# A gate tile ahead of the inversion, an earlier order of small work, and turned sample-state products in a hybrid decoder step

### Which function is being tuned?

```python
P = xn @ p['w_in']
...
# prompt, one chunk: a triangular system with unit diagonal
sol = lax.linalg.triangular_solve(A, rhs, left_side=True, lower=True, unit_diagonal=True)
...
def dn_step(S, inp):                       # the 8 sample tokens, 4 heads, S is 128 x 128
    q, k, v, g, beta = inp
    S = S * jnp.exp(g)[..., None, None]
    kv = jnp.einsum('bhkv,bhk->bhv', S, k)
    delta = (v - kv) * beta[..., None]
    S = S + k[..., :, None] * delta[..., None, :]
    return S, jnp.einsum('bhkv,bhk->bhv', S, q)
...
ga = jax.nn.sigmoid(P[..., O_GATE:O_GATE + D_MODEL])
gb = jax.nn.sigmoid(P[..., O_GATE + D_MODEL:])
m = ga * (o_dn @ p['w_up_dn']) + gb * (o_rw @ p['w_up_rw'])
out = m @ p['w_out']
```

### What does the change do?

Three things are done together.

1. The early part. The small projection (beta and alpha, 128x8 operands) is issued in pieces behind the "kr" tiles instead of as one block behind "wag"; two "q" tiles are moved ahead of the transposes for the shift output; ScalarE's evacuation and tap of tile 5 of the convolution move behind the square root, the exponentials and the gate decays, and VectorE's taps of q are split around the reciprocal that follows this root.
2. The sample states. A state S (128x128) was the stationary operand and k and q of one token the two moving columns. Now GpSimd writes k and q of each head and token into a zeroed 128x16 block (its columns b and 8 + b), this block is the stationary operand, S the moving one, and the eight tokens of a head accumulate in 16 rows of a bank. ScalarE copies the rows, TensorE turns them back with four small transposes behind the first up-projection tile, and VectorE reads them there. The transposes of the RWKV prompt state move from ahead of these products to behind the last transposes of the recurrence. The sample tokens' transposes and VectorE's sample branch move one tile later in the up-projection.
3. The fourteenth gate tile (tile 43) joins the fill; its sum stays in bank 7 through the inversion and is copied out by ScalarE after it. Its weights are loaded as a second 128-column piece, and the rest of that block becomes 256 columns wide instead of 384.

```diff
@@ -247,14 +247,17 @@
         place = {i[0]: i for i in items}
-        IN_PARTS = {"g1": 256, "g2": 256, "g3": 128}
+        IN_PARTS = {"g1": (256,), "g2": (256,), "g3": (128, 128)}
         landed, count = {}, [0, 0, 0]
...
             count[i[2]] += 1
-            landed[i[0], 0] = landed[i[0], 1] = i[2], 16 * count[i[2]]
-            if i[0] in IN_PARTS:
-                count[1] += 1
-                landed[i[0], 0] = 1, 16 * count[1]
+            rest, f = (i[2], 16 * count[i[2]]), 0
+            for n, part in enumerate(IN_PARTS.get(i[0], ())):
+                count[1 + n] += 1
+                while part > 0:
+                    landed[i[0], f] = 1 + n, 16 * count[1 + n]
+                    part, f = part - 128, f + 1
+            landed.update({(i[0], f): rest for f in range(f, 4)})
 
...
@@ -414,6 +417,7 @@
         st = view(E, 32, 128)
+        sdm, mvt = view(I1, 4, 128), view(I1 + 512, 4, 128)
         stok = view(G + 4 * NX, 2, 512)
@@ -617,6 +621,14 @@
 
+            pool.wait_ge(dn_u, NCH)
+            pool.wait_ge(qk_done, 1)
+            step(nc.gpsimd.memset(sdm, 0.0))
+            step.sync()
+            step(nc.gpsimd.tensor_copy(sdm[:, :, 0:120:17], sd[:, 0:4, :]))
+            nc.gpsimd.tensor_copy(sdm[:, :, 8:128:17], sd[:, 4:8, :]).then_inc(consts, 1)
+            step.sync()
+            pool.wait_ge(consts, 3)
             pool.wait_ge(rw_y, NCH)
@@ -664,6 +676,13 @@
 
+            def turn_products():
+
+                pe.wait_ge(mv_copied.sem, mv_copied.at(1))
+                for h in range(DH):
+                    ins = nc.tensor.transpose(psv(5, 128, 16, at=16 * h), mvt[0:16, h, :], ident[0:16, 0:16])
+                ins.then_inc(sdn_mv, 1)
+
             def turn_keys():
@@ -692,7 +711,9 @@
                     w = wslot[slot].rearrange("p k n -> p (k n)").rearrange("p (k n) -> p k n", k=4)
-                if n == 2:
+                if n == 1:
+                    turn_products()
+                if n == 3:
                     sample_tokens()
...
...
@@ -961,11 +982,11 @@
 
-                dve.wait_ge(sdn_mv, 1)
+                dve.wait_ge(sdn_mv, 2)
                 dve.wait_ge(gexp_done.sem, gexp_done.at(1))
-                p2 = psv(3, 128, 32, 2)
-                step(tt(s32[3], p2[:, :, 1], s32[0], ALU.mult))
-                step(tt(s32[4], p2[:, :, 0], s32[0], ALU.mult))
+                p2 = psv(5, 128, 4, 16)
+                step(tt(s48[3], p2[:, :, 8:16], s48[0], ALU.mult))
+                step(tt(s48[4], p2[:, :, 0:8], s48[0], ALU.mult))
                 step.sync()
@@ -1019,7 +1040,7 @@
                     tt(mm_[:, f, :], p, gates(8 + f), ALU.mult).then_inc(up_used, 1)
-                    if n == 3:
+                    if n == 4:
                         sample_branch()
...
@@ -1221,8 +1242,8 @@
 
-        def wait_w(eng, name, half=1):
-            signal, n = landed[name, half]
+        def wait_w(eng, name, f=3):
+            signal, n = landed[name, f]
             eng.wait_ge(w_landed[signal], n)
@@ -1235,7 +1256,7 @@
 
-        FILL = [(name, f) for name in ("g0", "g1", "g2") for f in range(4)] + [("g3", 0)]
+        FILL = [(name, f) for name in ("g0", "g1", "g2") for f in range(4)] + [("g3", 0), ("g3", 1)]
 
@@ -1283,17 +1304,19 @@
                     before = [i[0] for i in items if i[2] == slot][use - 1]
-                    part = IN_PARTS.get(name, 0)
-                    if part:
+                    part = 0
+                    for w, width_in in enumerate(IN_PARTS.get(name, ())):
+                        cut = slice(part, part + width_in)
+                        part += width_in
                         sp.wait_ge(freed[before][0], freed[before][1] - 4 + part // 128)
-                        sp.dma_start(wslot[slot][:, :, 0:part], src[:, :, 0:part]).then_inc(w_landed[1], 16)
+                        sp.dma_start(wslot[slot][:, :, cut], src[:, :, cut]).then_inc(w_landed[1 + w], 16)
                     if name == "g3":
...
                 elif name in IN_PARTS:
-                    part = IN_PARTS[name]
+                    part = sum(IN_PARTS[name])
                     dst, src = wslot[slot][:, :, part:512], src[:, :, part:512]
@@ -1435,6 +1458,16 @@
                     tile[0] += 1
+                    if name == "kr":
+                        small_projection(f)
+
+            def small_projection(c):
+
+                cols, n = (ccols(c), TC) if c < NCH else (slice(NP, NC), NS)
+                for k in range(KT):
+                    ins = mm(psv(4, n, 8, at=8 * c), xnT[:, k, cols], wba[:, k, :], start=k == 0, stop=k == KT - 1)
+                if c == NCH:
+                    ins.then_inc(ba_ready.sem, 1)
 
@@ -1451,19 +1484,14 @@
 
-            for c in range(NCH + 1):
-                cols, n = (ccols(c), TC) if c < NCH else (slice(NP, NC), NS)
-                for k in range(KT):
-                    ins = mm(psv(4, n, 8, at=8 * c), xnT[:, k, cols], wba[:, k, :], start=k == 0, stop=k == KT - 1)
-            ins.then_inc(ba_ready.sem, 1)
-
+            project("q", part=(0, 2))
             pe.wait_ge(ba_used.sem, ba_used.at(1))
...
                     ins.then_inc(shift_t.sem, 1)
-            project("q")
+            project("q", part=(2, 4))
 
@@ -1597,9 +1625,7 @@
                 name, f = FILL[tile[0] - 30]
-                slot = wait_w(pe, name, 0)
-                if f >= 2:
-                    wait_w(pe, name)
+                slot = wait_w(pe, name, f)
                 for k in range(first, last):
@@ -1718,10 +1744,7 @@
                     right_side(0).then_inc(rw_r, 1)
-                    gate_tile(1, 0)
                 else:
-                    if c == 1:
-                        pe.wait_ge(proj_used, 44)
                     pe.wait_ge(dn_s_done, c)
@@ -1740,7 +1763,7 @@
                 pe.wait_ge(rw_r_done, c + 1)
-                pe.wait_ge(proj_used, (43, 45, 46)[c])
+                pe.wait_ge(proj_used, (44, 45, 46)[c])
                 for h in range(RH):
@@ -1784,11 +1807,6 @@
             turn_rw(NCH - 2, 1)
-            pe.wait_ge(rw_s_done, NCH)
-            for f in range(4):
-                for s in range(2):
-                    ins = mm(psv(7, 64, 128, at=128 * f), s_rw_p[:, f, 64 * s:64 * s + 64], ident, start=s == 0, stop=s == 1)
-            ins.then_inc(pst_t, 1)
             pe.wait_ge(syt_ready, 1)
@@ -1796,12 +1814,20 @@
             pe.wait_ge(st_in, 64)
+            pe.wait_ge(consts, 3)
+            pe.wait_ge(dn_s_done, NCH)
             for h in range(DH):
                 for b in range(NS):
-                    ins = mm(psv(3, 128, 2, at=2 * (8 * h + b)), st[:, 8 * h + b, :], sd[:, h:h + 5:4, b])
+                    ins = mm(psv(3, 16, 128, at=128 * h), sdm[:, h, 16 * b:16 * b + 16], st[:, 8 * h + b, :],
+                             start=b == 0, stop=b == NS - 1)
             ins.then_inc(sdn_mv, 1)
...
             turn_rw(NCH - 1, 4)
+            pe.wait_ge(rw_s_done, NCH)
+            for f in range(4):
+                for s in range(2):
+                    ins = mm(psv(7, 64, 128, at=128 * f), s_rw_p[:, f, 64 * s:64 * s + 64], ident, start=s == 0, stop=s == 1)
+            ins.then_inc(pst_t, 1)
             pe_rest(pe, mm, project)
@@ -1885,9 +1911,8 @@
                 tap(f).then_inc(tap_q.sem, 1)
-            for f in (4, 5):
-                evacuate([pre[:, f, 3 + PAD:3 + NC]])
-                tap(f).then_inc(tap_ka.sem, 1)
+            evacuate([pre[:, 4, 3 + PAD:3 + NC]])
+            tap(4).then_inc(tap_ka.sem, 1)
             act.wait_ge(norm_ready.sem, norm_ready.at(1))
@@ -1898,7 +1923,7 @@
             fn(gout[0:TC], gout[0:TC], ACT.Exp).then_inc(gexp_done.sem, 1)
-            for f in (6, 7):
+            for f in (5, 6, 7):
                 evacuate([pre[:, f, 3 + PAD:3 + NC]])
@@ -1956,7 +1981,7 @@
             evacuate(zs[3:4], ACT.Silu, NX, banks=4)
-            for n in range(len(FILL)):
+            for n in range(len(FILL) - 1):
                 act.wait_ge(proj_ready, tile[0] + 1)
@@ -2018,11 +2043,10 @@
             act.wait_ge(strw_sent, 32)
+            gate_out(1, 7)
             for c in range(NCH):
...
                 fn(r_bufw[0:TC], psv(4, TC, 512)).then_inc(rw_r_done, 1)
-                if c == 0:
-                    gate_out(1, 0)
                 if c > 0:
@@ -2054,6 +2078,8 @@
             turned_rw(NCH - 1, 4)
+            act.wait_ge(sdn_mv, 1)
+            fn(mvt[0:16].rearrange("p h v -> p (h v)"), psv(3, 16, 512)).then_inc(mv_copied.sem, 1)
             act_rest(act, step, fn, evacuate)
@@ -2153,7 +2179,8 @@
                         if j == 0:
-                            dve.wait_ge(ready.sem, ready.at(n + 1))
+                            signal, at_ = ready[n]
+                            dve.wait_ge(signal.sem, signal.at(at_))
                         else:
@@ -2172,14 +2199,15 @@
             cc = cconvT.rearrange("p f (b j) -> p f b j", j=3)
-            taps(0, range(4), tap_q)
```

(21 more changed lines are left out.)

### What did one profiled run look like?

How to read it: one execution, slowest core, us unless ns; L and a number is a source line. 1 busy time by engine, 2 the same in 40 slices (tenths; PEclk the granted TensorE clock), 3 DMA queues, 4 the chain that set the end, 5 groups by cost and what they waited for, 6 DMA issues and landing times.

```text
span 1167.7 us, 11377 instructions
## 1 busy us (share of the span) xinstructions
PE 996.7 (85%) x3771; PEld 566.7 (49%) x3771; DVE 713.6 (61%) x1879; ACT 270.0 (23%) x643; POOL 518.8 (44%) x580
## 2 busy tenths in 40 slices
PE   6999998989999998997997777777777777777788
PEld 5886677879997554763442222222222222222221
DVE  1025763985363626994756766765776776676553
ACT  2146544015233012211112111111121111111111
POOL 2000100000000004667577677777767777777763
PEclk9999989989997998998999999999999999999999
DMA  8342022450353617999999999999999999999997
GB/s 283 108 150 73 1 75 54 129 175 2 73 190 115 205 47 270 405 365 368 410 409 401 408 408 409 404 410 406 409 397 400 410 408 410 408 408 408 392 371 277
DMA packets 120824, 334.26 MB, mean 286 GB/s; under 512 B 19103, under 2 KB 35330, under 8 KB 120502
## 3 DMA queue, kind: packets, MB, share of 16 engines
q0 software_dynamic: 76032, 276.86, 60.2%
q1 hardware_dynamic: 44602, 56.64, 15.0%
q10 hardware_dynamic: 132, 0.04, 0.0%
HBM read 326.99 MB, written 5.74 MB: 285 GB/s over the span
## 4 chain that ended last, share of the span: by engine, by line
PE 34%; DMA 27%; DVE 20%; POOL 11%; issue 5%; ACT 2%; SPq 0%; DVEq 0%; POOLq 0%; ACTq 0%
PE bank L1408 32%; DMA sb_all<-in_peer_u,idx 17%; POOL sb_all L586 11%; DMA sb_all<-in_peer_v,idx 9%; DVE sb_all L1126 5%; ACT sb_all L1812 2%; DVE sb_all L1104 1%; DVE sb_all L1102 1%; DVE sb_all L1106 1%; DVE sb_all L2297 1%; DVE sb_all L2294 1%; DMA sb_all<-in_w_in 1%; DVE key_i L1074 1%; DVE sb_all L1067 1%; DVE key_i L1068 1%
## 5 line engine op out<-in xcount | busy, mean ns | idle before, releaser
L1408 PE MATMUL bank<-sb_all 128*128 128x512 f32 (+15 forms) x3462 | 964.2, 430 | 148.0 <-DMA sb_all<-in_peer_v,idx 132.7
L1408 PEld LDWEIGHTS bank<-sb_all 128*128 128x128 f32 (+7 forms) x3462 | 537.5, 186 | 569.3 <-DMA sb_all<-in_peer_v,idx 315.9
L1126 DVE CUSTOM_DVE_ANT_0 sb_all<-sb_all,bank 128x1024 f32<-128x1024 f32 x264 | 314.5, 1220 | 185.3 <-DMA sb_all<-in_peer_u,idx 185.0
L586 POOL DMA_INDIRECT sb_all<-in_peer_u,idx x264 | 252.0, 955 | 217.8 <-DVE idx L1110 103.2
L586 POOL DMA_INDIRECT sb_all<-in_peer_v,idx x264 | 253.9, 962 | 88.6 <-issue 66.4
L1812 ACT ACTIVATE sb_all<-sb_all 128x128 f32<-128x128 f32 (+10 forms) x367 | 144.9, 420 | 557.6 <-PE bank L1408 368.1
L1812 ACT ACTIVATE sb_all<-bank 128x264 f32<-128x264 f32 (+16 forms) x183 | 82.8, 468 | 323.7 <-PE bank L1408 273.3
L621 POOL IOTA sb_all<- 128x54 f32 x1 | 0.2, 184 | 162.8 <-PE bank L1408 162.8
L1398 POOL MEMSET sb_all<- 128x3456 f32 x1 | 3.0, 2986 | 131.5 <-DVE sb_all L2208 131.5
L2091 DVE SCALAR_TENSOR_TENSOR sb_all<-sb_all 128x288 f32<-128x288 f32 x14 | 6.1, 516 | 63.1 <-ACT sb_all L1812 63.1
L1812 ACT ACT_TABLE_LOAD x22 | 28.2, 1283 | 7.5 <-DVE sb_all L2229 3.9
(11 more groups left out here) (231 smaller groups left out, 423.6 us busy)
## 6 DMA issues: line engine op xcount, KB each, us to landing
sb_all<-in_w_in SPq DMA_DIRECT2D x8, 2048.0 KB, 7.8
sb_all<-in_peer_wq SPq DMA_DIRECT2D x4, 2048.0 KB, 17.6
sb_all<-in_w_in SPq DMA_DIRECT2D x5, 1024.0 KB, 5.1
sb_all<-in_peer_u,idx POOLq DMA_INDIRECT x264, 10.8
sb_all<-in_peer_v,idx POOLq DMA_INDIRECT x264, 10.8
out<-sb_all SPq DMA_DIRECT2D x8, 512.0 KB, 4.0
sb_all<-in_w_out SPq DMA_DIRECT2D x2, 2048.0 KB, 8.1
sb_all<-in_x_prompt SPq DMA_DIRECT2D x4, 512.0 KB, 4.0
```

Of the source, the lines that this page charges most:

```text
L586: pool.indirect_dma_start(ring[at % 8], None, table[0], bass.IndirectOffsetOnAxis(ap=idx[:, c:c + 1], axis=0)).then_inc(landed[at % 8], 16)
L1126: v.tensor_tensor_reduce(uring[i % 8], uring[i % 8], x, 1.0, 0.0, ALU.mult, ALU.add, hdot[:, u % 2, j:j + 1]).then_inc(u_free, 1)
L1408: return nc.tensor.matmul(out, lhsT, rhs, start=start, stop=stop, **kw)
```

### How fast was the old version?

| what | before |
|---|---|
| median of 3 runs | 1171.31 us (1167.8 to 1172.44) |
| the profiled execution | 1169.43 us, span 1167.7 us |
| TensorE (PE) busy | 996.7 us, 85% of the span |
| VectorE (DVE) busy | 713.6 us, 61% |
| GpSimd (POOL) busy | 518.8 us, 44% |
| ScalarE (ACT) busy | 270.0 us, 23% |
| mean granted TensorE clock | 0.974 |

### Faster or slower?

New time over old: 0.9878, so faster.

The changed kernel took 1157.27 us (median of 4 runs, 1154.06 to 1158.51) against 1170.75 us (median of 4, 1167.8 to 1172.44): a ratio of 0.9878, with a 95% interval of 0.9861 to 0.9896. It is 13.5 us faster, inside the stated range; the forecast was 17.6 us.

The account below looks back on a forecast made before the run. TensorE was taken to set the pace nearly always up to 375 us. Gains of 4.6 + 6.2 + 7.8 = 18.6 us, less 1 us, gave 17.6 us and 1153.7 us, range 1147.5 to 1161.5 us.

Parts of the forecast that it names:

- first step: Early part: TensorE's 3.06 us wait for ScalarE goes, better order of small products and transposes adds 1.5 us; 4.6 us total.
- reason for the states: Sample states: 128 moving columns and 16-column loads cut 64 instructions from 188 to 113 ns each, 12.01 to 7.3 us.
- The tile, forecast at 6.2 us: Inversion: 3.7 us of tile work fits into waits and leaves the path, 2.5 us of clock returns; 6.2 us.
- The states, forecast at 7.8 us: Sample states: products 4.7 us less, up-projection 1.2 us, state transposes inside the 2.68 us wait 1.9 us; 7.8 us.
- Idle that reappears: Whole kernel: 1 us taken off the summed gain for the new copy and turn and for reappearing idle.
- The danger named for the other side: Extra weight piece delays inverse blocks, sixteen-column products stay at low clock, early wait only moves: about 1177 us; slower: 0.02.

### Why was the prediction right in its range and wrong in its first step and in its reason for the states?

**What made the kernel faster.** Two of the three parts did it: the fourteenth gate tile and the turned state products. With the tile alone the kernel took 0.9950 of the time before (0.9930 to 0.9970), 5.9 us less; with tile and states but without the early part 0.9905 (0.9881 to 0.9928), 11.1 us less; with all three 0.9878 (0.9861 to 0.9896), 14.3 us by the ratio and 13.5 by the medians. The profiled executions of the kernel before and of the changed one give 6.8 us to the tile, 6.2 us to the states and 0.2 us to the early part, 13.15 in all. Most of what the states gave is the clock: at the same clock a state product of either form costs the same, 111 or 112 ns at the full clock. The forecast was 17.6 us. Against it the traces lack 4.4 us of the early part and 1.6 of the states; the tile gave 0.6 more, and the 1 us taken off for new waits is already inside these figures.

**The early part, forecast at 4.6 us, gave 0.2 us between the two profiled executions, 1.7 us between the means of four and three traces, and 1.5 to 3.2 us in the times: this step was wrong.** It was reasoned that a wait of 3.06 us for ScalarE would go, since the work ahead of the awaited root was moved behind it, and that a better order of small work would add 1.5 us. The wait did go. But the same part put two q tiles ahead of the shift transposes, and ScalarE copies these transposes ahead of a row of functions with five table loads, 1.28 us each in the trace. It now waited 1.42 us for them, used up the 3.10 us that it had had to spare, and made TensorE wait 0.97 us for the low-rank products; behind that the granted clock was 0.65 and then 0.50 until 105 us, that is, mostly at 1.2 GHz. This wait with the low clock behind it stands in all three traces of kernels with this early part, so it is no chance of one execution. With only the transposes put back ahead of q, TensorE ran through at 1.00, the stretch from the first projection to the convolution's transposes fell from 133.86 to 129.99 us, and the kernel took 1152.87 us, 4.4 us less than the changed one by the medians (3.4 by the ratios). That is 5.9 us less than with the whole early part undone (1158.80 us), so the forecast gain was there to be had, but not with the two q tiles moved. The failed step was to take a wait away on TensorE's side and not to follow ScalarE's chain back to what feeds it.

**The tile, forecast at 6.2 us, gave 6.8 in the traces.** Its 3.7 us of work (3.57 measured) were to fit into waits of 3.09 and 1.29 us and to leave the path behind the inversion, and 2.5 us were expected from the clock. It did fit: the stretch from the convolution's transposes to the inversion's first left product took 108.83 us before and 108.84 after. The stretch behind the inversion lost 3.58 us with the tile alone. The inversion took 30.87 instead of 34.05 us, 3.18 less, and started at a granted clock of 1.00 instead of 0.65. The gap is what stands behind this clock: in the kernel before with the gap filled by useless matmuls the inversion took 30.87 us too, as in every trace without the gap, and both traces with it have the low clock. Yet that kernel as a whole took 0.9992 (0.9976 to 1.0007) of the time before, so of these 3.2 us at most 2.8 reached its end, although its mean granted clock over ten runs was 0.979 against 0.975. The size of the clock's share is not settled: with the tile put back behind the inversion the gap cost 1.8 us, not 3.2. The stretch from the first projection to the inversion took between 242.2 and 245.8 us in four executions with the old early part, which is as much as the effect. The Trainium skill, TensorE: Matmul & The Clock Gate, section "What's actually happening", says that the same kernel shows the rise of the clock at other matmuls from run to run; these traces agree, with 30.93 and 29.23 us for the same 112 instructions.

**The states, forecast at 7.8 us, gave 6.2 in the traces: most of it from the clock and not from a cheaper instruction.** The products were to fall from 12.01 us, 188 ns an instruction at a clock of 0.58, to 7.3 us, 113 ns each. That sum sets a price taken mostly at 1.2 GHz against one at 2.4 GHz, without a reason why the new form should keep the full clock. At the same clock there is no difference: from one start to the next, the old form with two moving columns took 112 ns at 1.00 and 213 ns at 0.50, and the turned form with 128 took 111 and 213 ns. What changed is how long the clock stayed up. In the four traces with the old form 18 to 27 of the 64 instructions ran at 1.00 and all behind them at 0.50; with the turned form it was 48 in three traces and all in the fourth. So the products took 8.87 us in the changed kernel, at 0.81, and 7.22 us in the kernel with the tile put back behind the inversion, at 1.00.

The 1.9 us of transposes moved into the wait ahead of the up-projection did fit there (that wait went from 2.68 to 0.83 us), with 1.6 us left as gain after a new wait of 0.23 us. The last transposes of the recurrence took 0.5 us less, and the up-projection with what follows it 0.93 us less, where 1.2 was forecast for the up-projection alone. In the kernel whose products ran at 1.00 the stretch from the recurrence to the transposes ahead of the queries was 7.8 us shorter than with the old states, the tile set apart: the whole forecast. Undoing the states cost 6.20 us in the trace, but 3.5 us by the ratios; the pair with and without them on the old early part differs by 5.3 us. Both pairs have intervals of over 3 us to each side. The mean granted clock over all runs agrees in both: 0.985 with the turned states against 0.980, and 0.986 against 0.978. The product form and the place of the transposes ahead of it were never undone one without the other, so which of them keeps the clock up is not shown.

The Trainium skill, TensorE: Matmul & The Clock Gate, section "LDWEIGHTS (loading the stationary operand)", says that a load takes its number of columns divided by 1.2 GHz; as an estimate from it, 107 ns for 128 columns and 13 ns for 16. For 128 columns the traces are near it at the full clock, with 112 ns an instruction, and not at the half clock, with 213 ns, and the measurement decides. For 16 columns no run here shows it, as the 128 moving columns take longer.

**Idle that reappears was taken at 1 us and came to 1.2**, 0.97 in the early part and 0.23 ahead of the state products; what the sum lacked is the low clock behind the first of them. The new copy and the small transposes behind the first up-projection tile made no listed wait of TensorE. The danger named for the other side, a weight piece that delays the inverse blocks, did not come: TensorE no longer waits for them at all, and its wait for VectorE ahead of the first left product is 1.01 us instead of 1.29.

### What carries over to other kernels?

When a wait is taken from the busiest engine, list what the other engine does between its own last idle time and the awaited result, and ask of each part of the change whether it moves that idle time's releaser; a reordering that helps one wait can spend the slack of another. Fill a gap ahead of a long run of matmuls with useful work, and count the work in full but the clock only in part, as the same instructions met another clock in the next execution. And when two forms of a product are compared, compare their prices at the same granted clock first, and then ask which of them the clock stays up with: here the form with two moving columns cost as much an instruction as the one with 128, and lost by the clock that fell during it.

### What did the runs show of the hardware?

The granted clock fell without any long gap: after a wait of 0.97 us it was 0.65 and 0.50 over some 8 us, in all three traces with that wait nearly so, and in the stream of two-column products, in which TensorE is listed as busy all the time (12.00 of 12.00 us), it started at 1.00 and fell to 0.50 in each of four traces. Turned to 128 moving columns the stream was at 0.81 in three traces and at 1.00 in one. A float32 instruction with 128 stationary and two moving columns took 112 ns at 1.00, as long as one with 16 stationary and 128 moving columns, and both took 213 ns at 0.50. Where the clock falls differs between executions of nearly the same code by some 3 us in the first 260 us, so a gain of that size in a stretch of one trace is not yet one in the median: of the 3.18 us won in the inversion by filling the gap, at most 2.8 us reached the time.
